# Mixer steps across the pass boundaries in a hybrid encoder step: each later pair's inputs loaded at step 10 of the running pair

**Profiler page.** One profiled execution on the slowest core, in us unless ns is written; L12 is line 12 of the kernel. 1 busy time (PEld: TensorE's weight loads), 2 busy tenths in 40 slices (PEclk: granted clock), 3 DMA queues, 4 the chain that ended last, 5 costly groups with the idle time before them and its releaser, 6 DMA issues.

```text
span 1424.1 us, 27731 instructions; the slowest of 8 cores (1399.4 to 1424.1 us)
## 1 busy us (share of the span) xinstructions
PE 1190.7 (84%) x10655; PEld 1035.2 (73%) x10655; DVE 877.4 (62%) x2036; ACT 565.0 (40%) x983; POOL 248.8 (17%) x699
## 2 busy tenths in 40 slices
PE   4648898899988999988879959678669899999993
PEld 4645786577765787767868847667668689999993
DVE  6773777466763667657578344858537426666674
ACT  5443514334324334254262354434315225344442
POOL 6444032005050050500402200222200000000000
PEclk9877999899988999999889955878777768899997
DMA  7654535434234252245323332120165204555552
GB/s 210 207 173 149 170 113 164 161 117 144 76 97 163 65 174 90 65 146 167 134 87 130 103 79 63 55 78 24 48 219 178 82 26 134 168 178 178 177 179 48
DMA packets 82212, 178.74 MB, mean 126 GB/s; under 512 B 12144, under 2 KB 42256, under 8 KB 81696
## 3 DMA queue, kind: packets, MB, share of 16 engines
q1 hardware_dynamic: 81440, 176.41, 39.1%
q10 hardware_dynamic: 640, 0.56, 0.1%
HBM read 145.37 MB, written 31.57 MB: 124 GB/s over the span
## 4 chain that ended last, share of the span: by engine, by line
PE 52%; DVE 17%; issue 12%; ACT 6%; DVEq 6%; DMA 3%; POOLq 1%; ACTq 1%; POOL 0%; SPq 0%
PE banks L441 11%; PE banks L442 10%; PE banks L443 10%; PE banks L1729 6%; DVE uc_sb L1115 2%; DVE wlo_sb L1020 2%; ACT whi_sb L851 2%; PE banks L1882 1%; DVE rstd_sb L1169 1%; PE banks L805 1%; DVEq L1095 1%; PE banks L1491 1%; PE banks L1832 1%; DVE hl_sb L1039 1%; DMA ldb_sb<-x_t 1%
## 5 line engine op out<-in xcount | busy, mean ns | idle before, releaser
L441 PE MATMUL banks<-hh_sb,whi_sb 128*128 128x272 f32 (+3 forms) x1136 | 410.4, 361 | 62.2 <-DVE wlo_sb L1020 27.2
L442 PE MATMUL banks<-hh_sb,wlo_sb 128*128 128x272 f32 (+3 forms) x1136 | 383.3, 337 | 0.0
L443 PE MATMUL banks<-hl_sb,whi_sb 128*128 128x272 f32 (+3 forms) x1136 | 382.4, 337 | 0.0
L441 PEld LDWEIGHTS banks<-hh_sb,whi_sb 128*128 128x128 f32 x1136 | 239.4, 211 | 90.9 <-issue 37.2
L443 PEld LDWEIGHTS banks<-hl_sb,whi_sb 128*128 128x128 f32 x1136 | 240.4, 212 | 14.1
L442 PEld LDWEIGHTS banks<-hh_sb,wlo_sb 128*128 128x128 f32 x1136 | 241.4, 212 | 9.3
L1020 DVE TENSOR_TENSOR wlo_sb<-raw_sb,whi_sb 128x1024 fp32r<-128x1024 f32 x136 | 166.3, 1226 | 61.4 <-ACT whi_sb L851 59.4
L851 ACT ACTIVATE whi_sb<-raw_sb 128x1024 fp32r<-128x1024 f32 x136 | 141.2, 1048 | 60.8 <-PE banks L443 35.8
L1115 DVE SCALAR_TENSOR_TENSOR uc_sb<-ust_sb,par_sb,uc_sb 128x512 f32<-128x512 f32 (+1 forms) x120 | 83.5, 695 | 16.2 <-ACT uc_sb L914 9.8
L928 ACT ACTIVATE uc_sb<-uc_sb 128x512 f32<-128x512 f32 (+2 forms) x44 | 23.6, 537 | 138.5 <-DVE uc_sb L1115 110.7
L914 ACT ACTIVATE uc_sb<-ust_sb,par_sb 128x512 f32<-128x512 f32 (+1 forms) x40 | 30.4, 760 | 95.9 <-DVEq L1095 94.4
(11 more groups left out here) (487 smaller groups left out, 2268.2 us busy)
## 6 DMA issues: line engine op xcount, KB each, us to landing
raw_sb<-w SPq DMA_DIRECT2D x136, 512.0 KB, 4.0
whi_sb<-kept_dram SPq DMA_DIRECT2D x42, 512.0 KB, 4.5
wlo_sb<-kept_dram SPq DMA_DIRECT2D x42, 512.0 KB, 5.7
uc_dram<-uc_sb SPq DMA_DIRECT2D x36, 256.0 KB, 2.2
in_p_sb<-uc_dram SPq DMA_DIRECT2D x14, 512.0 KB, 5.1
kept_dram<-whi_sb SPq DMA_DIRECT2D x12, 512.0 KB, 5.8
kept_dram<-wlo_sb SPq DMA_DIRECT2D x12, 512.0 KB, 7.1
ldb_sb<-x_t SPq DMA_DIRECT2D x24, 256.0 KB, 3.2
```

Of the source, the lines that this page charges most:

```text
L441: eng.matmul(out, xh, yh, start=first, stop=False)
L442: eng.matmul(out, xl, yh, start=False, stop=False)
L443: return eng.matmul(out, xh, yl, start=False, stop=last)
```

**Old kernel.**

| | us |
|---|---|
| median of 3 runs | 1425.41 (1422.83 to 1428.14) |
| the profiled execution | 1425.86 |
| its span, slowest core (4) | 1424.1 |
| spans of the 8 cores | 1399.4 to 1424.1 |
| TensorE busy (PE) | 1190.7 (84%) |
| VectorE busy (DVE) | 877.4 (62%) |
| ScalarE busy (ACT) | 565.0 (40%) |
| GpSimd busy (POOL) | 248.8 (17%) |

**Computes.**

```python
u = rmsnorm(x, norm_mix_g) @ w_in
a_gate, a_x, b_z, b_xbc, b_dt, c_qkv, c_z, c_beta, c_a, d_u = split(u)
y_a = rglru(conv(a_x)) * gelu(a_gate)       # h_t = a_t h_{t-1} + b_t, width 256
y_b = ssd(conv(b_xbc), b_dt, b_z)           # chunked scan, 4 heads, state 128
y_c = gated_delta(conv(c_qkv), c_beta, c_a, c_z)
                                            # per chunk of 64: solve (I + L) T = rhs,
                                            # L strictly lower; state 64 x 64 per head
y_d = s5(d_u)                               # 16 groups, 64 complex states each
x = x + concat(y_a, y_b, y_c, y_d) @ w_out
x = x + cross_attend(rmsnorm(x), mem_k, mem_v)
x = x + swiglu(rmsnorm(x))
y = rmsnorm(x)
```

**Change tried.** The windows of passes 1 to LAST now begin after the statistics of the pass (three sections after its start) and end with those of the next pass: `zs` and `st` take steps, and a window holds half of the pair that follows in it and leaves half of its own last pair to the next window. Sections that are interleaved count twice, and `st` counts as 0.7 of a `u` section of its pass (`ST_SHARE`). Every pair but the first begins early now, so 220 steps are left of 223; the work of the three heads runs inside ws0 of the pair before. SP loads the inputs of every later pair at step 10 of the running pair, after waits for the stores of that pass and for two counters of the mixer (`ytr`, `xw`); pair 0's come at its own start. On VectorE one mixer step, where an `st` section has any, runs ahead of the reciprocal. Line numbers of the changed kernel lie 7 above those of the kernel before in the lines named here (L1169 is now L1176, L2882 is L2889).

Steps in each place:

| place | before | after |
|---|---|---|
| pass 1, body | 21 | 8 |
| pass 2, zs | 0 | 2 |
| pass 2, body | 41 | 33 |
| pass 3, zs and st | 0 | 6 and 2 |
| pass 3, body | 41 | 36 |
| LAST, zs and st | 0 | 3 and 1 |
| LAST, body | 41 | 48 |
| memory k: first section, st, others | 5, 0, 42 | 6, 4, 34 |
| memory v, four sections | 9, 8, 0, 0 | 8, 7, 7, 0 |

```diff
@@ -263,7 +263,8 @@
         first = len(secs)
         secs += stage_a(p, h, n)
         groups = [g for g in range(GN) if PASS_OF[g] == p - 1]
-        windows.append((tuple(groups) if p else "setup", first, len(secs) - 1))
+        windows.append((tuple(groups) if p else "setup", first + 3 if p else first + 2,
+                        len(secs) + 2 * (0 < p < LAST) - 2 * (p == 0)))
     h, n = new_h("M", LAST), new_norm("M", LAST)
     secs[-1].preps = preps("M", LAST, h, n)
     first = len(secs)
@@ -345,9 +346,13 @@
     plan = [0] * len(SECS)
     for name, first, end in WINDOWS:
         n = N_SETUP if name == "setup" else sum(sections_of_mixer(g) for g in name)
-        at = [i for i in range(first + (0 if SECS[first].kind == "k" else 2), end) if may_follow(i)]
-        if name != "setup" and together(end + 1):
-            at.append(end + 1)
+        if name != "setup" and GN - 1 not in name:
+            n += PAIR_SECTIONS // 2 * (0 not in name) - PAIR_SECTIONS // 2 * (GN - 2 not in name)
+        if name != "setup" and 0 in name:
+            n -= 1
+        if name != "setup" and 1 in name:
+            n += 1
+        at = [i for i in range(first, end + 1) if may_follow(i)]
         size = [dense_columns(i) for i in at]
         total, done, j = sum(size), 0, 0
         for i, c in zip(at, size):
@@ -362,7 +367,8 @@
 
 
     s = SECS[i]
-    return dict(u=KD * cols(s.p), k=KD * MEM, v=1.5 * KD * MEM).get(s.kind, 0)
+    size = dict(u=KD * cols(s.p), zs=KD * cols(s.p), st=ST_SHARE * KD * cols(s.p), k=KD * MEM, v=1.5 * KD * MEM)
+    return size.get(s.kind, 0) * (1 + together(i))
 
 
 def together(i):
@@ -372,18 +378,19 @@
 
 
 def may_follow(i):
-    return SECS[i].kind == "k" or not (SECS[i + 1].kind == "st" or together(i - 1))
+    return SECS[i].kind in ("k", "st") or not (SECS[i + 1].kind == "st" or together(i - 1))
 
 
 CHUNK_SECTIONS, SCALAR_SECTIONS, PAIR_SECTIONS, N_SETUP = 21, 4, 21, 15
 
 SHORT_TOP = 3
 LEFT_OUT = (14, 15, 16)
+ST_SHARE = 0.7
 
 
 def begins_early(g):
 
-    return 0 < g < GN - 1 and PASS_OF[g] == PASS_OF[g - 1]
+    return 0 < g < GN - 1
 
 
 def sections_of_mixer(g):
@@ -3034,13 +3041,13 @@
 
         def sp_pair(eng, g):
 
-            if not begins_early(g):
-                if g:
-                    eng.wait_ge(ms["upd"], GROUPS[g][0])
+            if g == 0:
                 sp_inputs(eng, g)
             for n in range(sections_of_mixer(g)):
-                if n == PAIR_SECTIONS // 2 and begins_early(g + 1):
-
+                if g + 1 < GN - 1 and n == (PAIR_SECTIONS // 2 if begins_early(g + 1) else sections_of_mixer(g) - 1):
+
+                    for slot in range(UCS):
+                        eng.wait_ge(uc_stored[slot], stored(Q_END[PASS_OF[g + 1]], slot))
                     eng.wait_ge(ms["ytr"], (g + 1) * per_pair["ytr"])
                     eng.wait_ge(ms["xw"], (g + 1) * per_pair["xw"])
                     sp_inputs(eng, g + 1)
@@ -3057,9 +3064,9 @@
 
             eng.wait_ge(setup_inv, 2)
             eng.wait_ge(setup_act, 5)
+            for slot in range(UCS):
+                eng.wait_ge(uc_stored[slot], stored(Q_END[PASS_OF[0]], slot))
             for g in range(GN - 1):
-                for slot in range(UCS):
-                    eng.wait_ge(uc_stored[slot], stored(Q_END[PASS_OF[g]], slot))
                 yield from sp_pair(eng, g)
             for slot in range(UCS):
                 eng.wait_ge(uc_stored[slot], stored(Q_END[LAST], slot))
@@ -3094,8 +3101,8 @@
             for i in range(len(SECS)):
                 done = 0
                 second = dve_second(eng, i - 1)
-                if mixers_first(i):
-                    for done in range(1, PLAN[i] + 1):
+                if mixers_first(i) or SECS[i].kind == "st":
+                    for done in range(1, (PLAN[i] if mixers_first(i) else min(1, PLAN[i])) + 1):
                         next(mix)
                         next(second, None)
                 for _ in second:
```

**After the run.** Faster: a run takes 1.1% less time than it did.

The changed kernel takes 1409.56 us (median of 4 runs, 1405.51 to 1414.17) beside 1425.63 us before (4 runs, 1422.83 to 1428.14). The ratio is 0.9889, with a 95% interval from 0.9853 to 0.9924: 1.1% faster, 16.1 us by the medians. The forecast was 1413 us, the range 1399 to 1430. In some executions of any of these kernels the cores of one die run at a lower clock than the others and the time is some per cent longer; ratios here leave these executions out, medians don't.

What follows compares the result with a forecast made beforehand. The prediction took the kernel as bound by TensorE in every pass, so that reordering pays only in idle time or clock. Its terms summed to -12.0 us, from 1425.9 to 1413.9, with the median 0.45 lower: 1413 us, range 1399 to 1430.

Steps and rivals of the forecast that it cites:

- Pass 0: Setup's steps moved about a section later find their input ready; only VectorE's wait counted: -2.2 us.
- Pass 1: Body, 21 steps to 8: a whole section between dependent steps removes idle but for the weight wait, -5 us.
- Passes 2 and 3: Bodies, three steps to a section instead of four: idle of 0.21 us a step, -5.3 and -3.2 us.
- zs sections: Steps in zs of passes 2, 3 and LAST: +4.4 us idle; st gaps of pass 3 and LAST: 0 and -1.3.
- LAST: Body, 41 steps to 48: seven more at 0.53 us and a third pair's tail with its waits, +5 us.
- K/V: Memory K/V: two steps of pair 6 come first and the own chunk's inputs load later, +3 us.
- Clock: Passes 2 and 3 get back part of their lost clock as idle is cut, -6.5 us; LAST may lose some.
- Rival 1: Clock of passes 2 and 3 comes back wholly, -13 for -6.5, zs steps cost 0.3: 1405 us; chance 0.12.
- Rival 2: Pass 1 turns weight-bound, with waits on the weight split, +14 us: 1427 us; chance 0.16.
- Rival 3: LAST falls to K/V's clock, 0.73 for 0.87, and grows by 29 us: 1442 us; chance 0.10.
- Rival 4: Dense matmuls on all cores pull a die's clock to 0.81 in pass 1, losing 10 us: 1423 us; chance 0.06.
- Rival 5: Pairs don't start earlier: SP's wait for a pass's stores holds their loads and weight loads; about 1425 us; chance 0.06.

Runs made afterwards that it cites:

- Experiment 8: The changed kernel with the setup's steps of pass 0 where they were before the change: 1407.99 us, ratio 0.9855 to the kernel before.
- experiment 3: The changed kernel without steps in zs and st of passes 2, 3 and LAST: 1410.23 us, ratio 0.9902 to the kernel before.
- 12 as 1, own start: The kernel before with half of pair 4 carried into LAST, pair 5 with head and loads at its own start: 1424.79 us, ratio 0.9983.
- 1 into LAST only: The kernel before with only pair 5 starting early across a pass boundary, half of pair 4 carried into LAST: 1421.05 us, ratio 0.9956.
- 11 and fill in LAST: The changed kernel with pair 6 ending in z, setup's steps as before, useless matmuls behind k-section steps and half-size ones in LAST: 1405.54 us, ratio 0.9850.
- experiments 6, 7 and 9: Useless matmuls added: behind the changed kernel's k-section steps, 1408.10 us; in its pass 1 st gap, 1411.50 us; behind LAST's steps of the kernel before, 1438.02 us.

**Why the prediction was right, and where not.**

**The sum was right, its terms were not.** It had -12.0 us, and -12.0 were measured to stage B. But it had -5.5 of idle and -6.5 of clock; measured were +1.9 and -14.1. That these two errors, +7.4 and -7.6 us, cancel is luck. The term of the clock was mis-sized by more than a factor of two, and the terms of idle failed as follows. (The forecast's own range, 1402 to 1424, is not the sum of the bounds as written either: they add up to -40 and +30 us, 1385 to 1455.) On core 4 the bodies of passes 1 to 3 are 89.3, 144.9 and 151.8 us long, for 86, 140 and 147 expected, and LAST 182.5 for 191.

- *Pass 0*, -2.2: +2.7 of idle. The wait was moved, not removed: the transposes start at once (102.33 us on core 4), but the dense section ahead of them waits for VectorE's split of its weights. Experiment 8 takes the loss back.

```profile
98.53 0.55 PE L448 MATMUL banks<-hh_sb,whi_sb 128*128 128x256 f32 x1 [15.69 <-DVE wlo_sb L1027]
```

- *Pass 1*, -5: -2.1. "A section later as well, which covers them" failed: pair 0's loads, behind the output store on SP, are issued at 142.31 us on core 4, ScalarE's squares of them wait, and TensorE's head waits for those, 1.5 to 4.8 us on the eight cores; in experiment 3, with the loads at 121.67 us, the head waits on none (timelines of SP, ScalarE and TensorE):

```profile
142.31 3.32 SPq L3059 DMA_DIRECT2D in_p_sb<-uc_dram  x4
```

```profile
149.80 0.63 ACT L2074 ACTIVATE k_sq_sb<-in_p_sb 128x512 f32<-128x512 f32 x1 [2.26 <-DMA in_p_sb<-uc_dram]
```

```profile
150.49 1.87 PE L1756 MATMUL banks<-halves_of_sb,k_sq_sb 128*128 128x2 f32 x8 [3.86 <-ACT k_sq_sb L2074]
```

- *Passes 2 and 3*, -5.3 and -3.2: -1.8 and +0.4. The step "three to a section between 0.18 and 0.28, 0.21 each" failed, since the last interleaved section holds 6 and 7 steps, while VectorE prepares the next pass beside them. On core 4 it has 6.5 of pass 2's 9.8 us of idle and 6.3 of pass 3's 12.0. The waits are for a pair's states: 3.51 us at 378.9, and in pass 3 (waits of TensorE, 436.9 to 588.7 us) L1773:

```profile
PE banks L1773 <- DVEq L2846: 4.4, 1, 4.4
PE banks L1736 <- DVE T_sb L2799: 3.6, 2, 1.8
```

- *zs sections*, +4.4, and the st gaps, 0 and -1.3: together -2.1. The mechanism in the gap of pass 3 was right: VectorE's y2 goes first, and the reciprocal starts 5.63 us after the ones-matmul's end (425.93 + 1.02 to 432.58), where it was 0.77, 4.9 us later for a forecast 4.3. On core 4:

```profile
425.93 1.02 PE L768 MATMUL banks<-acc_sb,ones_sb 128*128 128x512 f32 x2
...
430.48 2.00 PE L1889 MATMUL banks<-s_u_sb,lam_t_sb 128*128 128x64 f32 x16
436.88 0.77 PE L448 MATMUL banks<-hh_sb,whi_sb 128*128 128x512 f32 x1 [4.40 <-DVEq L1183]
```

```profile
432.58 3.35 DVE L1176 RECIPROCAL rstd_sb<-rms_sb 128x512 f32<-128x512 f32 x1
```

- *LAST*, +5: -0.5. Seven more steps cost no idle.
- *K/V*, +3: +5.3, within its bounds, but by other waits than the one named. The wait for the own inputs, 7.7 us on core 4 before, is gone; T of pair 6 is waited for instead, 10.0 us, and weights for 14.3 us where it was 7.7.
- *Three steps fewer*, -0.9: nothing of it shows; the work is 0.2 us more.
- *Clock*, -6.5: -14.1. I took it from passes 2 and 3 (they gave 4.4) and expected nothing or worse from LAST, which gave 9.0.

**Why LAST gained.** Its idle is the same, but it came in other pieces. TensorE's waits in LAST on core 4, the kernel before:

```profile
PE banks L1729 <- DVE T_sb L2792: 8.7, 4, 3.6
PE banks L1818 <- DVE lg_sb L2803: 6.0, 2, 4.0
PE banks L441 <- DVEq L1176: 3.2, 1, 3.2
PE banks L1857 <- DVE T_sb L2829: 2.7, 2, 2.5
```

And after:

```profile
PE banks L1736 <- DVE T_sb L2799: 4.5, 4, 1.8
PE banks L1736 <- DVEq L2828: 4.0, 5, 2.1
PE banks L1773 <- DVEq L2846: 3.7, 2, 2.3
PE banks L1814 <- DVEq L2828: 2.8, 4, 1.3
PE banks L1864 <- DVE T_sb L2836: 1.9, 2, 1.0
```

Before, the 4.0 us wait of L1818 at 696 us was followed by a stretch at 1.2 GHz, and the waits of L1857 and L1766 by another at 720 (windows of core 4; PEclk is the third column from the right):

```profile
696.00:710.00 14.00, 13.68 (x76) 12.67 (x76) 4.36 (x16) 5.25 (x15) 7.31 (x26) 0.51 0.17 49
720.00:727.00 7.00, 5.68 (x14) 3.48 (x15) 2.76 (x10) 1.19 (x2) 0.79 (x3) 0.51 0.20 80
```

After, the end of pair 5, where the wait of 2.48 us is one of 0.98 (at 722.9) and the other still 1.43 (at 725.8), ran at 1.00:

```profile
717.00:735.00 18.00, 15.11 (x120) 12.86 (x119) 12.53 (x51) 12.52 (x22) 1.16 (x5) 1.00 0.19 59
```

But a short wait is not always without a price. L1818's wait is 1.00 us after the change (L1825, at 702.96), and core 4 still ran 13.7 us at 1.2 GHz from there, as long as before, core 0 only 6.8. Just after the row above, a wait of 1.78 us was followed by 3.4 us at 1.2 GHz, as the same wait was before the change.

```profile
702.80:716.40 13.60, 13.45 (x74) 12.43 (x74) 6.34 (x18) 4.61 (x12) 11.13 (x31) 0.50 0.26 88
737.00:740.00 3.00, 3.00 (x30) 2.63 (x31) 0.99 (x3) 1.90 (x3) 0.00 (x0) 0.50 0.00 0
```

The means over the cores are clearer. For LAST, with the wait at its start, in us: TensorE's waits of over 2 us (a line that I drew), all its waits, and the clock lost:

| kernel | waits over 2 us | all waits | clock lost |
|---|---|---|---|
| before | 13.4 | 24.4 | 21.7 |
| 12 as 1, own start | 11.0 | 27.5 | 15.4 |
| 1 into LAST only | 7.9 | 23.8 | 13.0 |
| changed | 5.6 | 22.1 | 12.7 |
| 11 and fill in LAST | 0.0 | 15.8 | 7.4 |

The clock follows the first column and not the second: experiment 12 waits longer than the kernel before and loses 6 us less.

That occupation of TensorE sets the clock is shown by experiments 6, 7 and 9, which changed nothing else. That it was the long waits in LAST which the spread made short, and not another property of the order, is read from this table and from experiment 12; it was not tried by itself. The Trainium skill, "TensorE: Matmul & The Clock Gate", section "HAM oscillation — how this bites in real kernels", describes a kernel that falls back to half clock after each wait between its bursts of matmuls; LAST before the change agrees at its waits of 3.98 and 2.48 us (696 and 720 us).

**The rivals.** Rival 1 (the clock comes back wholly) was nearest: -13 us by clock, measured -14.1, but 9.0 of it in LAST and not where it looked. Its reason left out the start of pass 2, which has no steps either and stands at 0.89. Rival 2 did not come: outside K/V the waits on weights are 2.3 us on core 4 (16.6 less 14.3). Its second sign, a DMA share near 0.6 in pass 1, nearly came (0.56), but pass 1 has one wait of 1.8 us on weights there. Rival 3 was wrong in its sign: LAST's clock rose from 0.87 to 0.92 with more steps per section. Rival 4 did not come: pass 1, nearly all dense, ran at 0.93 on core 4, and no stretch of any core shows 0.81, so the peak-current rule that the prediction took from the Trainium skill, "TensorE: Matmul & The Clock Gate", section "Seeing it yourself", has no case in this execution's passes. For stage B before the change row and rule agree less than the prediction has it: cores 4 and 5 show 0.81 there, cores 6 and 7 of the same die don't. Rival 5 did not come either: pair 5's start, which waits 6.2 us in experiment 12, shows no such wait in the changed kernel.

**What to carry to other kernels.**

Split a stage's time into work at full clock, idle and clock lost before costing a reordering. Here work and idle stayed within 2 us, and the gain was in the third part, which no list of waits shows. Two orders of LAST with the same idle, one with it in few long waits and the other in many short ones, differ by 9 us here; that the length of the waits does it is the likely reading, not shown by itself. A matmul of no use in TensorE's waits can show whether the clock is what a stage loses; it may pay for itself, but here, at 18 us of fill for 18 us of clock, it gained some 3 us at most.

**What was not expected of the hardware.**

- Matmuls of no use were paid for by the clock almost to the microsecond: 18.3 us of work for 18.3 us of clock in K/V, 16.8 us of work for 10.9 us of clock and 6.5 us of idle in LAST of the kernel before.
- Filling the 5.1 us wait at the start of pass 1 removed the half-clock stretch behind it on all eight cores.
